# Late weights of a hybrid decoder layer stored piece by piece, contiguous per partition, for the narrowing DMAs

**Trace summary.** One profiled execution on the slowest core, in us unless ns is written; L12 is line 12 of the kernel. 1 busy time (PEld: TensorE's weight loads), 2 busy tenths in 40 slices (PEclk: granted clock), 3 DMA queues, 4 the chain that ended last, 5 costly groups with the idle time before them and its releaser, 6 DMA issues.

```text
span 1390.7 us, 21307 instructions; the slowest of 8 cores (1383.2 to 1390.7 us)
## 1 busy us (share of the span) xinstructions
PE 1347.4 (97%) x6630; PEld 645.1 (46%) x6630; DVE 759.3 (55%) x1284; ACT 594.8 (43%) x926; POOL 355.0 (26%) x320
## 2 busy tenths in 40 slices
PE   4999999999999989999999999999999999999997
PEld 0445555545565534444444444444444444444443
DVE  5166744424555565377268357537638627736734
ACT  0244444427677744336135225324423513613533
POOL 0412300007676233033033013104203303303301
PEclk9899999999999999999999999999999999999999
DMA  9989999636879779466468367457457637645733
GB/s 277 319 263 191 202 169 203 160 102 130 166 137 150 187 199 195 155 234 215 174 191 263 127 221 258 152 186 234 160 178 238 217 125 239 214 179 200 255 124 150
DMA packets 109950, 269.01 MB, mean 193 GB/s; under 512 B 6288, under 2 KB 74256, under 8 KB 92432
## 3 DMA queue, kind: packets, MB, share of 16 engines
q1 hardware_dynamic: 67856, 234.09, 51.6%
q0 software_dynamic: 16640, 16.78, 12.0%
q10 hardware_dynamic: 25344, 16.78, 3.9%
HBM read 248.75 MB, written 50.33 MB: 215 GB/s over the span
## 4 chain that ended last, share of the span: by engine, by line
PE 86%; DMA 6%; SPq 3%; DVE 3%; issue 2%; ACT 0%; POOL 0%; DVEq 0%; ACTq 0%; POOLq 0%
PE ps L334 51%; PE ps L342 8%; PE ps L505 7%; PE ps L367 7%; PE ps L463 6%; DMA sb_R<-scr_a 3%; PE ps L473 2%; DMA sb_xn<-x 2%; PE ps L326 2%; SPq L1338 2%; DMA sb_wb<-scr_w 1%; SPq L1340 1%; PE ps L356 1%; DVE sb_S L931 1%; DVE sb_small L750 0%
## 5 line engine op out<-in xcount | busy, mean ns | idle before, releaser
L334 PE MATMUL ps<-sb_hT,sb_wb 128*128 128x512 bf16 x2560 | 579.4, 380 | 2.7 <-DMA sb_wb<-scr_w 2.4
L334 PEld LDWEIGHTS ps<-sb_hT,sb_wb 128*128 128x128 bf16 x2560 | 250.8, 98 | 307.1 <-issue 9.4
L334 PE MATMUL ps<-sb_hT,sb_glu_all 128*128 128x512 bf16 x896 | 198.4, 379 | 0.9 <-ACT sb_hT L526 0.9
L1201 POOL TENSOR_TENSOR sb_S<-sb_S,sb_sq 128x512 f32<-128x512 f32 x56 | 81.5, 1455 | 461.5 <-ACT sb_sq L632 458.4
L334 PEld LDWEIGHTS ps<-sb_hT,sb_glu_all 128*128 128x128 bf16 x896 | 87.6, 98 | 102.1 <-issue 2.8
L1213 POOL TENSOR_TENSOR sb_t32a<-sb_ys,sb_meanB 128x512 f32<-128x512 bf16 x64 | 83.6, 1315 | 187.5 <-DVE sb_meanB L970 99.2
L505 PE MATMUL ps<-sb_s,sb_wb 128*128 128x512 bf16 x512 | 121.5, 379 | 5.0 <-DVE sb_s L921 5.0
L1112 POOL TENSOR_TENSOR sb_small<-sb_small 128x1 f32<-128x1 f32 x92 | 56.9, 618 | 268.9 <-DVE sb_small L759 183.6
L463 PE MATMUL ps<-sb_wb,sb_hT 128*128 128x512 bf16 x512 | 122.0, 382 | 0.0
L1061 DVE TENSOR_TENSOR sb_mbt<-ps,sb_sg 128x512 bf16<-128x512 f32 x64 | 44.3, 692 | 142.3 <-PE ps L342 139.6
L342 PE MATMUL ps<-sb_ys,sb_wb 128*128 128x512 bf16 x512 | 120.9, 379 | 0.0
(11 more groups left out here) (112 smaller groups left out, 1452.8 us busy)
## 6 DMA issues: line engine op xcount, KB each, us to landing
sb_wb<-scr_w SPq DMA_DIRECT2D x128, 1024.0 KB, 7.3
sb_xn<-x SPq DMA_DIRECT2D x32, 512.0 KB, 21.4
sb_xf<-x SPq DMA_DIRECT2D x32, 512.0 KB, 11.2
out<-sb_xf SPq DMA_DIRECT2D x30, 512.0 KB, 3.9
scr_w<-w_in POOLq DMA_DIRECT2D x10, 1024.0 KB, 33.8
sb_ada<-w_ada SPq DMA_DIRECT2D x8, 1024.0 KB, 21.2
scr_a<-sb_aTs ACTq DMA_DIRECT2D x16, 512.0 KB, 15.5
sb_R<-scr_a SPq DMA_DIRECT2D x32, 256.0 KB, 7.4
```

The source lines that it names most:

```text
L334: last = pe.matmul(b[:, :], w[:, kc, (n % 4) * 128:(n % 4) * 128 + 128], h_strip(i, kc), start=(kc == 0), stop=(kc == 7))
L1201: pool.tensor_tensor(out=S2[:, :], in0=S2[:, :], in1=sq[j % 2][:, :], op=ALU.add).then_inc(sem["pool_s2"], 1)
```

**Starting point.**

| | before |
|---|---|
| median of 3 runs | 1387.01 us (1384.92 the lowest) |
| the profiled execution's own time | 1392.22 us |
| its span on the slowest core | 1390.7 us (1383.2 to 1390.7 over the cores) |
| TensorE matmul busy | 1347.4 us (97%) |
| VectorE, ScalarE, GpSimd busy | 759.3, 594.8, 355.0 us |
| q0, the queue of the narrowing DMAs | 16640 packets, 16.78 MB, 12.0% of the 16 transfer engines' span |
| q1, the queue of SyncE | 67856 packets, 234.09 MB, 51.6% |

**Task.**

```python
D_MODEL, BATCH, SEQ, CHUNK = 1024, 8, 4096, 128      # conv width 31, 8 heads, float32

def layer(x, c):
    shift, scale, gate = split(c @ w_ada + b_ada, 3)
    h = rmsnorm(x, g_pre) * (1 + scale) + shift
    val, glu, za, u, v, zb, ga, gb = split(h @ w_in, 8)         # w_in is 1024 x 8192
    y = causal_depthwise_conv(val * sigmoid(glu), conv_w) + conv_b
    y_a = (silu(layernorm(y)) * silu(za)) @ w_conv_out
    v = layernorm(gelu(v))
    s = per_head(tril(w_s) @ v inside chunks of 128) + b_s
    y_b = (gelu(u) * s * silu(zb)) @ w_sgu_out
    merged = sigmoid(ga) * y_a + sigmoid(gb) * y_b
    return rmsnorm(x + gate * (merged @ w_o), g_final)
```

**Modification.** The host no longer passes `w_in`, `w_conv_out` and `w_sgu_out` as they are. It passes `w_glu`, the first 2048 columns of `w_in`, and `w_late`, sixteen pieces of [128, 4096] float32. In each, partition q holds its eight rows of 512 columns (kc = 0 to 7) one after the other. The source of a narrowing DMA is thereby 16 KB contiguous per partition where it was eight runs of 2 KB, 32 KB apart (4 KB apart for the two output weights). The target in `scr_w`, already 8 KB contiguous per partition, and the buffers of the v weights stay as they were. The rows of `w_glu` are 8 KB apart where those of `w_in` were 32 KB apart; each read of it still takes 4 KB per row.

```diff
-    win_d = dt_in("w_in", [D, 8 * D])
+    win_d = dt_in("w_glu", [D, 2 * D])
+    wlate_d = dt_in("w_late", [16, 128, 8 * T])
-    wco_d = dt_in("w_conv_out", [D, D])
-    wso_d = dt_in("w_sgu_out", [D, D])
...
-            def win_piece(name, half):
-                c0 = WIN_COL[name] + half * T
-                return win_d.rearrange("(kc q) n -> q kc n", q=128)[:, :, c0:c0 + T]
-
-            def late_source(name, half):
-                if name in ("ya", "yb"):
-                    w = wco_d if name == "ya" else wso_d
-                    return w.rearrange("(kc q) n -> q kc n", q=128)[:, :, half * T:half * T + T]
-                return win_piece(name, half)
-
             def cast():
                 k = n_cast[0]
-                pool.dma_start(out=scr_w[k], in_=late_source(*LATE[k])).then_inc(sem["cast%d" % n_cast[0]], 16)
+                pool.dma_start(out=scr_w[k], in_=wlate_d[k].rearrange("q (kc n) -> q kc n", kc=8)).then_inc(sem["cast%d" % n_cast[0]], 16)
                 n_cast[0] += 1
...
                 if i in (5, 6):
-                    pool.dma_start(out=vw[i - 5].ap(), in_=win_piece("v", i - 5)
+                    pool.dma_start(out=vw[i - 5].ap(), in_=wlate_d[14 + i - 5].rearrange("q (kc n) -> q kc n", kc=8)
                                    ).then_inc(sem["ld_w%d" % (i - 5)], 16)
...
+    def piece(name, half):
+        w = {"ya": inputs["w_conv_out"][0], "yb": inputs["w_sgu_out"][0]}.get(name)
+        if w is None:
+            w = inputs["w_in"][0][:, WIN_COL[name]:WIN_COL[name] + D]
+        return np.transpose(w[:, half * T:half * T + T].reshape(8, 128, T), (1, 0, 2)).reshape(128, 8 * T)
+
+    w_late = np.stack([piece(name, half) for name, half in LATE + [("v", 0), ("v", 1)]], axis=0)
     shared = {
-        "w_ada": f(inputs["w_ada"][0]), "b_gate_row": f(bgate_row), "w_in": f(inputs["w_in"][0]),
-        "taps": f(taps), "w_conv_out": f(inputs["w_conv_out"][0]), "w_sgu_out": f(inputs["w_sgu_out"][0]),
+        "w_ada": f(inputs["w_ada"][0]), "b_gate_row": f(bgate_row), "w_glu": f(inputs["w_in"][0][:, 0:2 * D]),
+        "taps": f(taps), "w_late": f(w_late),
```

**Effect.** Change in run time: +0.99%.

| | before | after |
|---|---|---|
| median | 1387.2 us (8 runs) | 1403.57 us (8 runs) |
| ratio after to before | | 1.0099, 95% interval 1.0082 to 1.0117 |
| the profiled execution: its span | 1390.7 us | 1399.9 us |
| spans of the cores in it | 1383.2 to 1390.7 us | 1382.0 to 1399.9 us |
| q0, the narrowing DMAs | 16640 packets, 12.0% | 960 packets, 8.8% |

The kernel became slower by 1.0%. Some executions of any kernel here run in a slower state of the chip; the medians are over all eight, the ratios leave those out. The metric is the slowest core. In the profiled execution the mean of the eight spans rose by 5.3 us only (1386.9 to 1392.3 us); what rose more is the worst of them.

A forecast was written before the change was run, and what follows sets the result against it. TensorE was taken to bound the kernel, busy 1347.4 of 1390.7 us. Waits of 6.2 us and perhaps 2 us of clock could go; about half of 8 us was expected back: 1387 - 4 = 1383 us, range 1377 to 1391 us.

The forecast's parts named there:

- fewer and longer packets: Narrowing queue, 110 to 330 us: 8218 packets of about 1 KB; longer runs should save descriptors and per-packet time, no size given.
- 3.8 us for the convolution's input: TensorE's waits for reads of the convolution input, which share the transfer engines; 3.8 us counted among what can go.
- 2.4 us for a weight piece: TensorE's wait for a narrowed weight piece, later than the 110 to 330 us stretch; 2.4 us counted among what can go.
- 2 us of clock: In the stretch with these waits the granted clock is 0.97; perhaps 2 us more could go.
- the run as 8 KB of target per partition: Narrowing DMAs: runs become 16 KB of source and 8 KB of target per partition, from 2 KB and 1 KB.
- The strongest other way: Long packets delay convolution-input reads in seven later groups, 2.5 us each: adds 18 us, ends at 1405 us; no separate chance.
- a hold-up of 3.7 us: The awaited weight piece was said to be held back 3.7 us by the narrowing of the convolution's output weights.
- everything ahead of the narrowing DMAs as untouched: The 18.7 us wait on w_ada lies ahead of everything touched; the GLU weights read there keep 4 KB runs.

**Why the prediction was wrong.**

The prediction was 1383 us, 4 us faster, with a range of 1377 to 1391 us. The kernel became 1.0% slower instead (ratio 1.0099, 1.0082 to 1.0117).

**The main cause: packets that became too long beside a transfer with a deadline.** With source and target contiguous across partitions as well, a narrowing DMA goes in 48 packets where it went in 1040, and the long ones hold a transfer engine for about 4 us each (an estimate: 144 packets of three DMAs took 70.7% of 16 engines over 36 us; before, 2590 short ones took 71.6%). Three such DMAs are issued at 510 to 515 us, and at 512.88 us the load of the second piece of w_sgu_out, which TensorE needs 21 us later. It took 13.3 us to land before, on the slowest core, and 30.6 us after. TensorE stood for 9.6 us, and ran the eight matmuls behind it in 3.27 us instead of 1.89 us. All eight cores have this wait, 5.0 to 11.5 us. A piece waits for about as long as three DMAs of 2 long packets per engine need, 6 * 4 = 24 us by that estimate, and for its own transfer (7.0 us in the median of such loads): that is what a queue with long packets does to its neighbours if the engine changes queues between packets. The Trainium skill, page "DMA: Bandwidth & Descriptors", section "Queues, rings and completion order", says that each engine goes round its queues and drains a whole packet before it switches; the landing times of this case agree with that: over all cores, 8.4 to 14.4 us with 1 KB packets, 17.7 to 23.7 us with 8 KB and 25.3 to 33.0 us with 33 KB, for the same bytes.

**The test by undoing it.** With the new weight array padded so that packets are 1 KB again, and all else of the change kept, the kernel took 0.9975 of the time before (0.9957 to 0.9993). With short packets for only the last three narrowing DMAs it took 1.0017 of it. The full change took 1.0099 of it on one chip and 1.0093 on another. So the last three DMAs carry about 0.8% of the time, some 11 us, and the packet length of all of them about 1.2%, of which the new placement gives 0.25% back. The mean over the eight cores, which no single late core decides, says the same more plainly: against the kernel before on the same chip it lay 0.8 us lower with the last three short, 1.0 us lower with all short, and 9.3 us higher with the full change. GpSimd's shorter issue of these DMAs is not the cause: with packets held to 8 KB it was as short (0.54 against 0.53 us), and the kernel took 1.0008 of the time before.

**What the prediction had right, and what came near by luck.** TensorE bounds the kernel, and the queue's share of the engines fell, from 12.0% to 8.8% on the slowest cores. The waits for the convolution's input went from 4.2 us on the worst core to none on any. But the reason was not the one given, fewer and longer packets: with the new array padded, the packets were as many and as short as before, and these waits were gone just the same. That kernel was 0.25% faster, 3.5 us, close to the 4 us forecast but by the new placement and with no longer packet in it. What longer packets saved in queue time (9.3 to 10.7% of the engines over the cores with 1 KB packets, 8.0 to 9.1% with 8 KB) did not show in the time: the kernel with 8 KB packets took 1.0008 of the time before. Why the placement alone helps was not tried.

**The step that failed: less work on the queue taken for less waiting.** The prediction reasoned that longer runs save per-packet time, added up what could then go, 3.8 us for the convolution's input, 2.4 us for a weight piece and 2 us of clock, and took half of it. What one long packet does to a load in another queue was put at nothing in that sum. Measured, TensorE waited 9.6 us for a weight piece on the slowest core, where the 2.4 us before were to shrink. The step also took the run as 8 KB of target per partition. The packets were four times that, as 128 neighbouring rows of 8 KB are one run of 1 MB. With padding that keeps them at 8 KB the kernel took 1.0008 of the time before (0.9992 to 1.0023).

**The strongest other way was named, with the wrong victim.** As a rival, the prediction gave 1405 us for long packets that hold the engines, and ended its range at 1391 us all the same. That 1405 us lies close to the 1403.57 us measured is luck: it was made of seven late reads of the convolution's input, and those reads got quicker, 7.4 to 4.2 us in the median. The victims were a weight piece that is needed 21 us after its issue, and a later load of w_ada. The second is a smaller part of the loss: that load, issued at 153.4 us among two narrowing DMAs issued from 152.8 to 153.8 us, landed in 34.4 us on core 7, where the two such loads took 6 to 12 us over the cores before. VectorE stood for 14.5 us and then TensorE for 4.7 us. How many cores are hit that hard differs from run to run: three of eight in the first trace of the change, four of eight when the GLU weights were read from w_in as before, none when the full change was measured again on another chip, where the loss was 0.93% without it. Where it came, the slowest cores had it: with the GLU weights read as before, four cores had this wait, and also the longer waits for the weight piece, and ended at 1398 to 1400 us, the others at 1384 to 1387 us. What decides which cores are hit is open.

**A wait was put down to the wrong transfer.** The prediction tied TensorE's 2.4 us for a piece before to a hold-up of 3.7 us behind the narrowing of w_conv_out. The piece TensorE waited for was the first of the gate za, issued at 527.53 us and 17.5 us on its way. The hold-up came afterwards and concerned a later piece: the narrowing of w_conv_out issued at 509.5 us landed 55.2 us later, the load behind it went out at 564.8 us, and TensorE did not wait for it.

**A smaller part, not settled.** The prediction took everything ahead of the narrowing DMAs as untouched, since the GLU weights keep their 4 KB runs. The wait for the normalised x near 80 us lies there and grew. In the mean of the cores it was 4.1 and 5.3 us in the two traces that read the GLU weights from rows 32 KB apart, and 7.0 to 8.7 us in the six that read them from rows 8 KB apart. That speaks for the new GLU array as its cause, yet the time of the kernel with the old GLU reads and the new pieces (ratio 1.0088) can't be told from that of the full change (1.0093). Why nearer rows should be slower was not tried.

**What to carry to other kernels.**

A longer run is good for the queue that has it and can be bad for every other queue on the same engines, so before a background transfer is made contiguous, look for the transfers with a deadline beside it: time from issue to need, less the landing time now, is the slack that the longer packets eat (21 less 13 us here). Fewer packets and shorter medians are no sign of a gain by themselves. A layout may be contiguous further than one partition; count the packets of the queue in the profile, and break the run with a few bytes of padding where it must stay short. Judge by the slowest core and the single latest landing: here nearly every median landing improved while the kernel lost 1%.

**What was unexpected in the hardware.**

A narrowing DMA of 1 MB of bf16 went in 48 packets, 144 or 1040, by nothing but padding of its source. The queue's share of the engines over the span was 7.8 to 10.2% over the cores of the three traces with 48 packets, 8.0 to 9.1% with 144 and 9.3 to 10.7% with 1040: above 8 KB, length saved next to nothing. Issuing one took GpSimd 0.53 us with long packets, 0.54 us with 8 KB ones, 0.78 us with short ones from the padded array and 0.87 us before. TensorE's wait for VectorE's product (sb_s) at the start of phase 3 went with it, 3.0 us where each issue of the last three took 0.53 to 0.62 us and 4.6 to 5.0 us where it took 0.77 us or more, on all cores of all kernels measured. VectorE's operations there also last longer beside GpSimd's, 1.93 us for a product that takes 0.43 us elsewhere. That the shorter issue is the cause is not shown by a run of its own. It is the one gain of the change that padding every run gave back.
